# First normalisation computed in place in the accumulator, with the accumulator held until a tile is scaled, and its last root estimates ahead of some casts

## The chip, the cores and the metric

One core of a Trainium2 chip runs the whole block in one launch. The time is that of the device for one execution, in microseconds (us). Three executions of the kernel before took 1683.13, 1684.24 and 1685.01 us.

## The reference

A decoder block for 1024 tokens of 1024 features in float32. Two token mixers (a gated linear recurrence and a softmax attention with forget gates) are merged by gates and multiplied by `w_o`. What the change touches comes after that:

```
mix = merged @ w_o
h   = layer_norm(ALPHA * h + mix, ln1_g, ln1_b)          # the first normalisation behind the mixers
ff  = square(relu(h @ w_ff1)) @ w_ff2
ple = sigmoid(h @ w_pg) * (p @ w_p)
h   = layer_norm(ALPHA * h + ff + ple, ln2_g, ln2_b)
```

A layer_norm takes mean and variance of a token over its 1024 features, subtracts the mean, multiplies by 1/sqrt(variance + 1e-5) and by g, and adds b.

## The kernel before, in words

Every engine runs its own list of instructions in order; semaphores tie the lists together. A float32 product is made of three passes of TensorE over parts (a high part in fp32r and the rest, the "low part"), so weights and activations are split first: ScalarE (ACT) casts the high part, GpSimd (POOL) or VectorE (DVE) subtracts it from the original. A "page" is 128 x 1024 words of SBUF; a PSUM tensor (`dense0`, `dense1`, `mixA`, `mixB`) is 128 x 1024 words too.

The stretch around the change, from 887 to about 1005 us of the profile, turns features x tokens into tokens x features and back, token tile by token tile (t = 0 to 7, 128 tokens each):

- TensorE makes the products with `w_o` in two halves of tokens. In the second half, behind job m (m = 0 to 3), `turn_mix(m)` transposes tile m of the mix into `mixA` with eight 128x128 transposes. `turn_mix(t)` first waits for `r_done` to reach t: the sum of the tile before has been read out of `mixA`.
- VectorE adds ALPHA times the tile's old activations, which SyncE has loaded from DRAM (`h_scratch`) into one of three pages, takes the statistics (`norm_stats`: two bn_stats of 512 columns and an aggregate), and normalises (`norm_apply`): subtract the mean and multiply by g, wait for the estimate of the root, two small Newton steps (`newton`), multiply by the root and add b. All of this stands in the page `PG_R[t % 3]`; `h1_ready` counts the finished tiles.
- ScalarE makes the root estimates (`rstd_estimate(TT + t)`: a logarithm and an exponential of one column, with a wait for the tile's statistics in front) at fixed places of its own list.
- TensorE transposes the finished tile back into `mixB` (`turn_h1`). `turn_h1(t)` waits for `h1_ready` and for the readers of the tile before: `h1_low(t - 1)` for the early tiles, the last reader in `token_sums(t - 1)` (it counts `b_split`) for tiles above 4.
- ScalarE copies and casts the turned rows (`h1_high`, two instructions); VectorE takes low parts (`h1_low`) for tiles 0 to 3 and sums and low parts (`token_sums`) for 4 to 7. From tile 4 on POOL adds a sum (`token_sum`) and four low parts (`token_low`), between which stands ScalarE's cast `t_high`.
- Beside tiles 4 and 5 TensorE makes eight embedding products (`emb_job`, "pw"), which ScalarE takes out with `take_pw(m)`: it waits until the page's store of two products ago has landed, and it issues the store of the product before. The next products, `early_product(e, i)`, wait for all eight (`pw_ready`). Their weights for e = 2 and 3 are loaded by SyncE when the last stores have landed, and cast by ScalarE (`early_high`).
- Then comes a long sequence `SEQ` of products (pair q, kind i). POOL makes the weight sums (`weight_sum`) and their low parts (`sum_low`) for the kinds 5, 6, 3 and 7. These follow `token_low(5, ...)` in its list.

Of the kernel before, what the change touches and what calls it, by code (L numbers as in the profile page):

```python
# [17 lines left out]
ALU = mybir.AluOpType  # L18
# [6 lines left out]
TT = S // P  # L25
# [10 lines left out]
ALPHA = 2.0 ** 0.25  # L36
# [78 lines left out]
PG_R, PG_G1, PG_B1, PG_PTH, PG_PTL, PG_PRAW = (19, 20, 51), 21, 22, 23, 25, 19  # L115
# [122 lines left out]
def block_kernel(nc, x, p, ln0_g, ln0_b, w_in, hg_lb, hg_norm_g, fox_fb, w_a, w_b, w_o, ln1_g, ln1_b,  # L238
                 w_ff1, w_ff2, w_pg, w_p, ln2_g, ln2_b, c_ident, c_causal, c_masks,
                 h_scratch, c_scratch, pw_scratch, acc_scratch, act_scratch, out):  # L240
    with ExitStack() as ctx:
# [19 lines left out]
        def F(page, off=0, n=1024):  # L261
            t, at = f32_pages[page + off // 1024]
            return t[:, at + off % 1024:at + off % 1024 + n]

        def R(page, off=0, n=1024):
# [16 lines left out]
        mv = sb("mv", [P, 2, 2], F32)  # L282
# [9 lines left out]
        mixA = ctx.enter_context(nc.psum_tensor("mixA", [P, 2 * HALF], F32))  # L292
# [48 lines left out]
        mt_turned, r_done, h1_ready, h1_turned, h1_hi, h1_split = (  # L341
            sem("mt_turned"), sem("r_done"), sem("h1_ready"), sem("h1_turned"), sem("h1_hi"), sem("h1_split"))
# [83 lines left out]
        def done(eng, *name):  # L426

            eng.wait_ge(mm_done, JOB[name] + 1)
# [434 lines left out]
        def _(pe):  # L863
# [81 lines left out]
            for t in range(TT + 1):  # L945
                if t < TT:
                    dst = (mixA, mixB)[t % 2]
# [171 lines left out]
            def turn_mix(t):  # L1119
                pe.wait_ge(mix_ready, KD * (1 + t // 4))  # L1120
                if t:
                    pe.wait_ge(r_done, t)
                else:
                    pe.wait_ge(pe_split, 1)
                for k in range(KD):
                    ins = nc.tensor.transpose(mixA[:, k * P:(k + 1) * P], F(PG_MIX + k, t * P, P), ident[:, :])
                ins.then_inc(mt_turned, 1)
# [71 lines left out]
            def evicted(q, i):  # L1199

                if i == 1:
                    pe.wait_ge(cp_done, CP_N[q, i])
                else:
                    pe.wait_ge(cd_done, CD_N[q, i])

            for n, (q, i) in enumerate(SEQ):
                if i in SUMS:
                    pe.wait_ge(sum_split, SUM_N[q, i])
                else:
                    pe.wait_ge(raw_split, RAW_N[q, i])  # L1210
                if q == 0:
                    if i != 3:
                        pe.wait_ge(t_split, 8 + (5, 6, 7, 4).index(i) + 1)
                    pe.wait_ge(b_split, {5: 4, 6: 5, 3: 6, 7: 7, 4: 8}[i])
                if n < 2:
                    pe.wait_ge(r_done, TT)
                elif n < 4:
                    pe.wait_ge(b_split, 6)
                elif n < 8:
                    pe.wait_ge(early_out, n + 1)  # L1220
                else:
                    evicted(*SEQ[n - 8])
                seven(banks[(n + 4) % 8], SLOT[i], i).then_inc(prod_done, 1)
# [53 lines left out]
        def _(act):  # L1277
# [17 lines left out]
            def rstd_estimate(tile):  # L1295

                i = tile % 2
                act.wait_ge(var_ready, tile + 1)
                own_step(A(rstd[:, i, 0:1], mv[:, i, 1:2], ACT.Ln, bias=eps[:, 0:1]))
                A(rstd[:, i, 0:1], rstd[:, i, 0:1], ACT.Exp, scale=-0.5).then_inc(rs_est, 1)  # L1300
# [175 lines left out]
            for G in range(16 * NPAIR + 4):  # L1476
                if 1 <= G < 65:
                    g = G - 1
# [7 lines left out]
                if 1 <= G < 65:  # L1486
                    g = G - 1
# [3 lines left out]
                if 2 <= G < 66:  # L1491
                    g = G - 2
# [6 lines left out]
                if G >= 4 and G % 2 == 0:  # L1499
                    m = (G - 4) // 2  # L1500
# [35 lines left out]
            def h1_high(t):  # L1536
                cols = slice(t * P, (t + 1) * P)
                mixed = mixB[:, :].rearrange("q (k n) -> q k n", k=KD)
                act.wait_ge(h1_turned, t + 1)
                if t == TT - 1:  # L1540
                    act.wait_ge(t_sum, 11)
                nc.scalar.copy(x_raw[:, :, cols], mixed).then_inc(h1_raw, 1)
                if t < 4:
                    nc.scalar.copy(b_hi[:, :, cols], mixed).then_inc(h1_hi, 1)
                else:
                    act.wait_ge(h1_raw, t + 1)
                    nc.scalar.copy(b22_hi_all[:, :, (t - 4) * P:(t - 3) * P], x_raw[:, 4:8, cols]).then_inc(b22_hi, 1)
# [26 lines left out]
            def take_pw(m):  # L1574
                if m >= 2:
                    act.wait_ge(pw_stored[m % 2], 16 * (m // 2))
                scaled_copy(PW_STAGE[m % 2], pw_ready, 1.0, "pw", m)
                if m:
                    store_pw(m - 1)
# [9 lines left out]
            def early_take(e, i):  # L1589
                n = 2 * e + i - 1  # L1590
                act.wait_ge(prod_done, n + 1)
                if n == 0:
                    done(act, "pw", KD - 1)
                nc.scalar.copy(half(PG_P1E if i == 1 else PG_C11E, e), banks[n % 4]).then_inc(early_out, 1)
# [15 lines left out]
                nc.scalar.copy(as4(slot_half(q, i, False)), src).then_inc(s_hi, 1)  # L1610

            rstd_estimate(TT + 4)
            for m in range(4):
                take_pw(m)
            h1_high(4)
            rstd_estimate(TT + 5)
            early_high(0, 1)
            early_high(0, 2)
            take_pw(4)
            take_pw(5)  # L1620
            t_high(4)
            take_pw(6)
            take_pw(7)
            store_pw(7)
            h1_high(5)
            rstd_estimate(TT + 6)
            early_high(1, 1)
            early_high(1, 2)
            for i in (1, 2):
# [1 line left out]
                early_take(0, i)  # L1631
            t_high(5)
            early_take(1, 1)
            h1_high(6)
            early_take(1, 2)
            rstd_estimate(TT + 7)
            for i in (1, 2):
                early_high(3, i)
                early_take(2, i)
# [119 lines left out]
        def _(dve):  # L1759
            V = nc.vector  # L1760
            count = [0]

            def then(ins):

                count[0] += 1
                ins.then_inc(dve_step, 1)
                dve.wait_ge(dve_step, count[0])
# [5 lines left out]
            def norm_stats(src, i):  # L1773

                V.bn_stats(stats[:, i, 0, :], src[:, 0:HALF])
                then(V.bn_stats(stats[:, i, 1, :], src[:, HALF:]))
                V.bn_aggr(mv[:, i, :], stats[:, i, :, :]).then_inc(var_ready, 1)
# [8 lines left out]
                then(V.tensor_scalar(work, est, est, hv, ALU.mult, ALU.mult))  # L1786
                then(V.tensor_scalar(res, work, 1.5, est, ALU.add, ALU.mult))

            def norm_apply(dst, src, i, g, b, tile):

                res = rstd[:, i, 2:3]
                dve.wait_ge(var_ready, tile + 1)
                half_var(i)
                then(V.scalar_tensor_tensor(out=dst, in0=src, scalar=mv[:, i, 0:1], in1=g,
                                            op0=ALU.subtract, op1=ALU.mult))
                dve.wait_ge(rs_est, tile + 1)
                newton(i)
                return V.scalar_tensor_tensor(out=dst, in0=dst, scalar=res, in1=b,
                                              op0=ALU.mult, op1=ALU.add)

            def low_part(lo_all, hi_all, src, t):
# [193 lines left out]
            for G in range(16 * NPAIR + 4):  # L1995
                if 1 <= G < 65:
                    g = G - 1
# [4 lines left out]
                if G < 64:  # L2002
# [8 lines left out]
                    if G == 53:  # L2011
                        dve.wait_ge(qk_lo, NHG + 16)
                    V.tensor_tensor_reduce(out=F(score_page(G), 0, L), in0=mixA[:, 0:L],
                                           in1=F(PG_NEGC[hh % 2], 0, L), scale=1.0, scalar=-3.0e38,
                                           op0=ALU.add, op1=ALU.max,
# [3 lines left out]
                if 2 <= G < 66:  # L2019
                    g = G - 2  # L2020
# [9 lines left out]
                if G >= 5 and G % 2 == 1:  # L2030
                    m = (G - 5) // 2
# [11 lines left out]
            for k in range(8):  # L2043
                dve.wait_ge(y_hi, k + 1)
                src, hi, lo = ((F(PG_YA + k), PG_YAH[k], PG_YAL[k]) if k < 4
                               else (F(PG_YB[k - 4]), PG_YBH[k - 4], PG_YBL[k - 4]))
# [94 lines left out]
            for t in range(TT + 1):  # L2141
                if t == TT // 2:
                    h1_low(t - 2)
                    h1_low(t - 1)
                if t < TT:
                    r = F(PG_R[t % 3])
                    dve.wait_ge(hr_in[t % 3], 16 * (t // 3 + 1))
                    dve.wait_ge(mt_turned, t + 1)
                    V.scalar_tensor_tensor(out=r, in0=r, scalar=ALPHA, in1=mixA[:, :], op0=ALU.mult,
                                           op1=ALU.add).then_inc(r_done, 1)  # L2150
                    dve.wait_ge(r_done, t + 1)
                    norm_stats(r, t % 2)
                    norm_apply(r, r, t % 2, F(PG_G1), F(PG_B1), TT + t).then_inc(h1_ready, 1)
                if 2 <= t < 4:
                    h1_low(t - 2)
                elif t > 4:
                    if t == 6:
                        early_low(1, 1)
                        early_low(1, 2)
                    token_sums(t - 1)  # L2160
                if t == 5:
                    early_low(0, 1)
                    early_low(0, 2)
                elif t == 6:
                    early_low(2, 1)
                    early_low(2, 2)
                elif t == 7:
                    early_low(3, 1)
                    early_low(3, 2)
# [40 lines left out]
            for n, (q, i) in enumerate(SEQ):  # L2210
                if q < NPG:
                    dve.wait_ge(early_out, 2 * NPG)
                    p1, u5, u2 = half(PG_P1E, q), half(PG_U, 1), half(PG_U, 0)
                    dst = lambda c: pg_half(q, c)
                else:
                    p1, u5, u2 = half(PG_P1, q % 2), half(PG_U5, q % 2), half(PG_U2, q % 2)
                    dst = lambda c: sq_half(q, c)
# [106 lines left out]
            for w in range(LAST4):  # L2324
                h, i, d = FW[w]
# [97 lines left out]
```

## Time and profile before

| what | value |
|---|---|
| median of three executions | 1684.24 us |
| the profiled execution | 1683.45 us |
| its span in the trace | 1681.6 us |
| TensorE busy in the span | 96% |
| VectorE, ScalarE, GpSimd busy | 65%, 41%, 40% |
| mean granted TensorE clock | 0.993 |

The span runs from the first to the last instruction of the trace; 1.85 us of the execution's time lie outside it. Every start below is in microseconds of that span. A row of the timeline has start, duration, engine, source line, operation, tiles and shape; the square bracket is the idle time of the engine in front of it and what ended it. One row can merge several instructions (x8). Matmuls overlap in the pipe, so that durations add up to more than the distance between starts; the text uses distances.

### The profile page before, as it was taken

The numbers are of one execution on the slowest core, as the hardware profiler recorded it, in microseconds if no ns is written. First come the engines' busy times: TensorE is split into PE (matmuls) and PEld (weight loads), VectorE is DVE, ScalarE is ACT, GpSimd is POOL, SyncE is SP. The second block draws the span as 40 slices with busy tenths as digits, with TensorE's granted clock in tenths as the row PEclk, the third lists the DMA queues.
The fourth block names the chain that finished last, engine by engine and source line by source line (L and its number), as shares of the span: only waits on it lengthen the run. The fifth ranks groups of instructions, "written<-read, shape, count | busy, mean of one in ns | idle before, by whom it ended". The sixth has DMA issues, their size and how long they took to land.

```text
span 1681.6 us, 21300 instructions
## 1 busy us (share of the span) xinstructions
PE 1621.8 (96%) x8016; PEld 1358.2 (81%) x8016; DVE 1087.3 (65%) x1680; ACT 694.0 (41%) x1083; POOL 665.3 (40%) x470
## 2 busy tenths in 40 slices
PE   4999999999999999999999999999999999999997
PEld 3888888888888878878887878888888888888886
DVE  7649887734777620026606589987656679857977
ACT  2233544235888750021133453354455443433342
POOL 3132222151324243344445188666655513332334
PEclk9999999999999999999999999999999999999998
DMA  8121100111011121111234434555443498868672
GB/s 278 66 60 33 31 26 22 30 51 38 1 51 51 38 64 51 50 50 39 75 116 134 171 118 153 182 198 178 162 142 138 155 344 273 264 187 236 198 221 101
DMA packets 207925, 200.79 MB, mean 119 GB/s; under 512 B 8520, under 2 KB 178760, under 8 KB 205776
## 3 DMA queue, kind: packets, MB, share of 16 engines
q1 hardware_dynamic: 204656, 188.35, 36.0%
q10 hardware_dynamic: 3168, 11.08, 1.7%
q8 instruction: 65, 1.06, 0.3%
q14 instruction: 36, 0.29, 0.1%
HBM read 153.23 MB, written 46.17 MB: 119 GB/s over the span
## 4 chain that ended last, share of the span: by engine, by line
PE 83%; DVE 6%; ACT 3%; POOL 2%; issue 2%; DMA 2%; SPq 1%; ACTq 0%; DVEq 0%; POOLq 0%
PE dense L879 12%; PE dense L869 6%; PE dense L871 6%; PE dense L873 6%; PE dense L1169 3%; PE dense L1171 3%; PE dense L1170 3%; PE dense L1249 3%; PE dense L1251 3%; PE dense L1250 3%; PE mixA L991 2%; PE mixA L1169 2%; PE mixA L1171 2%; PE mixB L1171 2%; PE mixB L1169 2%
## 5 line engine op out<-in xcount | busy, mean ns | idle before, releaser
L879 PE MATMUL dense<-parts 128*128 128x512 f32 x1008 | 246.7, 396 | 1.3 <-ACT page L1327 1.3
L759 POOL CAST parts<-page 128x1024 fp32r<-128x1024 f32 x55 | 60.5, 1100 | 436.2 <-PE dense L873 214.8
L879 PEld LDWEIGHTS dense<-parts 128*128 128x128 f32 x1008 | 184.3, 188 | 36.8 <-POOL parts L762 1.5
L762 POOL TENSOR_TENSOR parts<-page,parts 128x512 fp32r<-128x512 f32 x134 | 192.0, 1453 | 45.1 <-ACT parts L1563 40.7
L869 PE MATMUL dense<-parts 128*128 128x512 f32 x544 | 191.0, 413 | 6.4 <-DVE page L1880 4.8
L871 PE MATMUL dense<-parts 128*128 128x512 f32 x544 | 179.7, 393 | 0.0
L873 PE MATMUL dense<-parts 128*128 128x512 f32 x544 | 179.0, 391 | 0.0
L843 POOL TENSOR_TENSOR parts<-page,parts 128x512 fp32r<-128x512 f32 x52 | 87.0, 1696 | 208.7 <-ACT parts L1683 208.7
L805 POOL TENSOR_TENSOR page<-page 128x512 f32<-128x512 f32 x80 | 122.4, 1530 | 65.7 <-PE dense L1171 25.8
L813 POOL TENSOR_TENSOR parts<-page,parts 128x512 fp32r<-128x512 f32 x80 | 115.7, 1448 | 50.6 <-ACT parts L1610 44.4
L873 PEld LDWEIGHTS dense<-parts 128*128 128x128 f32 x544 | 102.4, 188 | 22.8
L871 PEld LDWEIGHTS dense<-parts 128*128 128x128 f32 x544 | 102.4, 188 | 21.8
L1693 ACT CAST parts<-page 128x1024 fp32r<-128x1024 f32 x56 | 58.5, 1052 | 144.6 <-DVE page L2281 124.8
L869 PEld LDWEIGHTS dense<-parts 128*128 128x128 f32 x544 | 95.6, 190 | 24.6 <-issue 9.8
L1169 PE MATMUL dense<-parts 128*128 128x512 f32 x288 | 113.7, 395 | 0.8 <-issue 0.5
L1171 PE MATMUL dense<-parts 128*128 128x512 f32 x288 | 112.8, 392 | 0.0
L1170 PE MATMUL dense<-parts 128*128 128x512 f32 x288 | 112.8, 392 | 0.0
L1610 ACT CAST parts<-page 128x512 fp32r<-128x512 f32 x132 | 78.5, 614 | 70.6 <-POOL page L805 64.0
L2047 DVE TENSOR_TENSOR parts<-page,parts 128x1024 fp32r<-128x1024 f32 x8 | 12.9, 1673 | 135.2 <-ACT parts L1516 135.2
L738 POOL TENSOR_TENSOR parts<-page,parts 64x512 fp32r<-64x512 f32 x32 | 42.7, 1355 | 124.6 <-DVE parts L2040 107.2
L1249 PE MATMUL dense<-parts 128*128 128x512 f32 x224 | 87.4, 390 | 1.3 <-DVE parts L2206 1.3
L1251 PE MATMUL dense<-parts 128*128 128x512 f32 x224 | 87.2, 389 | 0.0
(248 smaller groups left out, 3902.0 us busy)
## 6 DMA issues: line engine op xcount, KB each, us to landing
page<-in_w_ff SPq DMA_DIRECT2D x104, 512.0 KB, 5.9
page<-act_scratch SPq DMA_DIRECT2D x56, 512.0 KB, 5.8
page<-in_w_in SPq DMA_DIRECT2D x90, 256.0 KB, 3.3
act_scratch<-page SPq DMA_DIRECT2D x16, 1024.0 KB, 3.9
act_scratch<-page SPq DMA_DIRECT2D x16, 768.0 KB, 7.2
page<-in_w_o SPq DMA_DIRECT2D x32, 256.0 KB, 3.2
h_scratch<-page ACTq DMA_DIRECT2D x8, 512.0 KB, 2.7
page<-c_scratch SPq DMA_DIRECT2D x8, 512.0 KB, 5.1
```

The costliest lines, as they stand in the source:

```text
L762: ins = nc.gpsimd.tensor_tensor(R(lo, at, HALF), F(raw_page(c), at, HALF), R(hi, at, HALF).bitcast(F32), ALU.subtract)
L805: PT(raw(i), a, b, op).then_inc(s_sum, 1)
L813: PT(slot_half(q, i, True), F(SLOT[i], HALF, HALF), slot_half(q, i, False).bitcast(F32), ALU.subtract).then_inc(sum_split, 1)
L869: mm(o, whi, x_, start=first, stop=False)
L871: mm(o, whi, x_, start=False, stop=False)
L873: ins = mm(o, wlo, x_, start=False, stop=last)
L879: ins = mm(o, wlo if n == 2 else whi, x_, start=first and n == 0, stop=last and n == 2)
L1169: mm(o, hi, x_part(i, k, False), start=k == 0, stop=False)
L1170: mm(o, hi, x_part(i, k, True), start=False, stop=False)
L1171: ins = mm(o, lo, x_part(i, k, False), start=False, stop=k == 3)
L1249: mm(o[:, cols], hi, xh, start=j == 0, stop=False)
L1251: ins = mm(o[:, cols], lo, xh, start=False, stop=j == 7)
```

## The change

Three edits. The sum, the centred tile and the statistics now stand in `mixA` itself, and only the last step writes the page; `turn_mix(t)` waits until the tile before is scaled (`h1_ready`) and no longer until it is summed (`r_done`); the estimates of tiles 5, 6 and 7 move forward in ScalarE's list: tile 5's from behind `h1_high(4)` to before `take_pw(3)`, tile 6's from behind `h1_high(5)` to before `take_pw(7)`, tile 7's from behind `early_take(1, 2)` to before `h1_high(6)`. No instruction is added or removed.

```diff
             def turn_mix(t):
                 if t:
-                    pe.wait_ge(r_done, t)
+                    pe.wait_ge(h1_ready, t)
...
                 if n < 2:
-                    pe.wait_ge(r_done, TT)
+                    pe.wait_ge(h1_ready, TT)
...
-            for m in range(4):
+            for m in range(3):
                 take_pw(m)
+            rstd_estimate(TT + 5)
+            take_pw(3)
             h1_high(4)
-            rstd_estimate(TT + 5)
...
             take_pw(6)
+            rstd_estimate(TT + 6)
             take_pw(7)
             store_pw(7)
             h1_high(5)
-            rstd_estimate(TT + 6)
...
             early_take(1, 1)
+            rstd_estimate(TT + 7)
             h1_high(6)
             early_take(1, 2)
-            rstd_estimate(TT + 7)
...
-            def norm_apply(dst, src, i, g, b, tile):
-
+            def norm_apply(dst, src, i, g, b, tile, mid=None):
+                mid = dst if mid is None else mid
...
-                then(V.scalar_tensor_tensor(out=dst, in0=src, scalar=mv[:, i, 0:1], in1=g,
+                then(V.scalar_tensor_tensor(out=mid, in0=src, scalar=mv[:, i, 0:1], in1=g,
...
-                return V.scalar_tensor_tensor(out=dst, in0=dst, scalar=res, in1=b,
+                return V.scalar_tensor_tensor(out=dst, in0=mid, scalar=res, in1=b,
...
-                    V.scalar_tensor_tensor(out=r, in0=r, scalar=ALPHA, in1=mixA[:, :], op0=ALU.mult,
+                    V.scalar_tensor_tensor(out=mixA[:, :], in0=r, scalar=ALPHA, in1=mixA[:, :], op0=ALU.mult,
                                            op1=ALU.add).then_inc(r_done, 1)
...
-                    norm_stats(r, t % 2)
-                    norm_apply(r, r, t % 2, F(PG_G1), F(PG_B1), TT + t).then_inc(h1_ready, 1)
+                    norm_stats(mixA[:, :], t % 2)
+                    norm_apply(r, mixA[:, :], t % 2, F(PG_G1), F(PG_B1), TT + t, mixA[:, :]).then_inc(h1_ready, 1)
```

## Rows read from the trace of the kernel before

**Rows 1.** The page, part 1: busy time, share, instructions.
```profile
PE 1621.8 (96%) x8016; PEld 1358.2 (81%) x8016; DVE 1087.3 (65%) x1680; ACT 694.0 (41%) x1083; POOL 665.3 (40%) x470
```

**Rows 2.** Timeline of PE: turns and the products behind them.
```profile
893.74 1.04 PE L1126 MATMUL mixA<-ident,page 128*128 128x128 f32 x8
...
907.79 1.06 PE L1126 MATMUL mixA<-ident,page 128*128 128x128 f32 x8 [1.19 <-DVE page L2149]
...
922.30 1.06 PE L1140 MATMUL mixB<-ident,page 128*128 128x128 f32 x8 [0.77 <-issue]
...
935.84 1.09 PE L1126 MATMUL mixA<-ident,page 128*128 128x128 f32 x8 [0.68 <-ACT page L1558]
942.26 1.04 PE L1126 MATMUL mixA<-ident,page 128*128 128x128 f32 x8
...
984.16 1.94 PE L1140 MATMUL mixB<-ident,page 128*128 128x128 f32 x8 [2.88 <-issue]
...
993.40 0.39 PE L1169 MATMUL mixA<-parts 128*128 128x512 f32 x1
...
1004.75 0.50 PE L1169 MATMUL dense<-parts 128*128 128x512 f32 x1 [0.31 <-POOL parts L813]
```

**Rows 3.** Timeline of DVE: tile 0's sum and last step, tile 2's sum.
```profile
892.04 1.22 DVE L2149 SCALAR_TENSOR_TENSOR page<-page,mixA 128x1024 f32<-128x1024 f32 x1 [17.71 <-DMA page<-h_scratch]
...
896.79 1.28 DVE L1798 SCALAR_TENSOR_TENSOR page<-page,rstd 128x1024 f32<-128x1024 f32 x1
...
906.42 1.22 DVE L2149 SCALAR_TENSOR_TENSOR page<-page,mixA 128x1024 f32<-128x1024 f32 x1 [2.39 <-DMA page<-h_scratch]
```

**Rows 4.** Timeline of DVE: tiles 5, 6 and 7.
```profile
951.98 0.27 DVE L1786 TENSOR_SCALAR rstd<-rstd 128x1 f32<-128x1 f32 x1 [4.39 <-ACT rstd L1300]
...
965.36 0.27 DVE L1786 TENSOR_SCALAR rstd<-rstd 128x1 f32<-128x1 f32 x1 [3.62 <-ACT rstd L1300]
...
975.07 1.74 DVE L1794 SCALAR_TENSOR_TENSOR page<-page,mv 128x1024 f32<-128x1024 f32 x1
978.55 0.27 DVE L1786 TENSOR_SCALAR rstd<-rstd 128x1 f32<-128x1 f32 x1 [1.75 <-ACT rstd L1300]
...
979.11 2.43 DVE L1798 SCALAR_TENSOR_TENSOR page<-page,rstd 128x1024 f32<-128x1024 f32 x1
```

**Rows 5.** By source line, whole kernel; duration is ns min/median/max.
```profile
L1794 DVE SCALAR_TENSOR_TENSOR page<-page,mv x16: 1274/1277/2684, 12.1 to 975.1; 128x1024 f32<-128x1024 f32 x16
L2306 DVE SCALAR_TENSOR_TENSOR dense<-dense,mv,page x4: 1293/1293/1293, 1647.8 to 1675.1; 128x1024 f32<-128x1024 f32 x4
L2314 DVE SCALAR_TENSOR_TENSOR page<-dense,rstd,page x4: 1283/1284/1284, 1650.3 to 1677.1; 128x1024 f32<-128x1024 f32 x4
```

**Rows 6.** Windows: stretch, its length, PE busy, granted clock, DMA.
```profile
297.70:300.60 2.90, 2.82 (x8) 0.50 0.41 120
...
983.70:990.20 6.50, 6.04 (x19) 0.50 0.42 131
```

**Rows 7.** Timeline of PE: another long wait, earlier.
```profile
297.78 1.19 PE L869 MATMUL dense<-parts 128*128 128x512 f32 x2 [4.77 <-DVE page L1880]
```

**Rows 8.** Timeline of ACT, 961 to 972 us.
```profile
961.74 1.02 ACT L1361 ACTIVATE page<-dense 128x1024 f32<-128x1024 f32 x1 [1.58 <-DMA pw_scratch<-page]
...
968.82 0.62 ACT L1587 CAST parts<-page 128x512 fp32r<-128x512 f32 x1 [2.53 <-DMA page<-in_w_pg]
...
971.20 1.92 ACT L1553 CAST parts<-page 128x2048 fp32r<-128x2048 f32 x1 [0.28 <-POOL page L769]
```

**Rows 9.** Timeline of POOL, 973 to 1005 us.
```profile
973.20 6.02 POOL L774 TENSOR_TENSOR parts<-page,parts 128x512 fp32r<-128x512 f32 x4 [2.08 <-ACT parts L1553]
...
980.63 2.05 POOL L805 TENSOR_TENSOR page<-page 128x512 f32<-128x512 f32 x1 [0.17 <-POOL page L805]
982.95 1.27 POOL L769 TENSOR_TENSOR page<-page 128x512 f32<-128x512 f32 x1 [0.28 <-DVE page L2107]
...
1003.14 1.55 POOL L813 TENSOR_TENSOR parts<-page,parts 128x512 fp32r<-128x512 f32 x1
```

## The prediction, made before the changed kernel ran

> **What bounds the kernel now.** I read the page's busy shares first: TensorE is busy 96% of the span [rows 1], so the time is the length of its list plus its few waits. I then listed those waits on its timeline. Between 887 and 1005 us, the stretch that the change touches, it waits 1.19, 0.77, 0.68, 2.88 and 0.31 us [rows 2]. After 1004.75 the table of waits gives it some 3 us up to the end, none tied to this stretch. So whatever shift TensorE has at 1004.75 is, nearly unchanged, the change of the whole time. Each wait there was traced to its releaser: the first is for the sum of tile 2 (907.64, from 906.42 plus 1.22) [rows 3]; the 0.77 is for `h1_low(1)`; the 2.88 is for `token_sums(6)`, which is late because tile 7 stood 1.75 us for its root and then ran beside POOL [rows 4]; the 0.31 is for POOL [rows 2]. Last I read the granted clock, because the 2.88 us wait has an after-effect: from 983.7 to 990.2 the clock is 0.50, that is 1.2 instead of 2.4 GHz [rows 6].
>
> **The arithmetic itself costs nothing.** The new forms stand in the trace already, on the result tiles. Centring PSUM to PSUM takes 1293 ns, scaling PSUM to page 1284 [rows 5], against 1277 for the page form. The statistics differ by under 5 ns. The sum now writes PSUM: between 1.22 as now and 1.29 like the centring. That is at most 0.1 us per tile, and I take 0. No instruction is added; the three moved estimates are 0.49 us of ScalarE each wherever they stand.
>
> The Trainium skill (Vector Engine (DVE) Microarchitecture Reference, section 7, Points that are easy to get wrong) states that this instruction halves its throughput with two SBUF sources that are not bf16. By that rule the two steps of each tile, now with one source in PSUM, would run in about half the time. The rows disagree: 1277 with two pages, 1293 and 1284 with one source in PSUM [rows 5].
>
> **One thing does get cheaper: sharing with POOL.** Where a step with two pages as sources meets a POOL operation, both stretch: tile 7's centring took 1.74 and its scaling 2.43 [rows 4] instead of 1.28, and POOL's four low parts took 6.02 and its sum 2.05 [rows 9] where the same instructions alone take about 1.28 each. The steps with one source in PSUM (the sum from `mixA`) stay at 1.21 to 1.22 also beside POOL, and I assume so for the new forms.
>
> **The new wait, tile by tile.** `turn_mix(t)` now waits for the scaled tile, and all of TensorE's list stands behind it.
> - Turn 1 stood at 893.74. Tile 0 is scaled at 896.79 + 1.28 = 898.07 [rows 3]; with 0.15 to release (907.64 to 907.79) the turn starts at 898.2: **+4.5 us**. Nothing hides it, since tile 0's start at 892.04 hangs on a transfer that the change doesn't touch [rows 3].
> - The clock. After 2.88 us of waiting the clock fell, and the turn and two products from 984.16 to 993.40 took 9.24 where a turn and the same amount of work take 6.4 [rows 2, 6]: 2.85 lost. After the 4.77 us wait at 297.78 the low clock lasted 2.9 us more [rows 6, 7]: 1.45 lost. The new wait of 4.5 lies between the two, so 1.4 to 2.9, and I take 2.2. Shift now **+6.7**.
> - Turn 2: tile 1 is turned at the low clock (2.4 us instead of 1.2 until its sum starts), then its 6.03 us on VectorE (892.04 to 898.07) end at about 906.7, as TensorE arrives at 906.8. No wait.
> - Turn 3: turn to sum 1.2 (935.84 to 937.05 for tile 4), 6.03, release 0.15: 7.4 us from turn to turn, where TensorE needs 6.4. So turn 3 waits 1.0, in place of the 1.19 of before: 906.8 + 7.4 = 914.2, **+6.4**.
> - The 0.77 us for `h1_low(1)` is absorbed: it ends near 925.5 and TensorE comes at 928: **+5.6**.
> - Turn 5: 935.84 to 942.26 is 6.4 and becomes 7.4 [rows 2]: **+6.6**. Turns 6 and 7 have VectorE's other work between and do not wait: tile 5 loses its wait of 4.39 and tile 6 its 3.62 [rows 4], so they are scaled before TensorE comes.
> - The moved estimates. Tile 5's is due when `take_pw(2)` is out, and holds up `take_pw(3)` by nothing, as that waits for a store. It leaves 0.44 us of ScalarE's list before `take_pw(4)`, so everything behind comes 0.44 sooner against TensorE: +6.15. Tile 6's falls into the 1.58 us for a store [rows 8]. Tile 7's may hold `h1_high(6)` by up to 0.7, which is not late, since `token_sums(6)` waits for the scaled tile 7 anyway. At the first early product TensorE stands at **+6.1**.
> - `turn_h1(7)`: TensorE arrives at 981.3 + 6.1 = 987.4. Tile 7 starts some 5.0 later than before (977.2, behind `early_low(2, 2)`, whose cast hangs on the weights of e = 2), runs 6.0 without the 1.75 wait and without POOL's stretch, and `token_sums(6)` ends 2.6 later, at 985.9. The 2.88 us are gone (+3.2), and with them the low clock, 2.85: TensorE reaches the first product of the sequence, 993.40 before, at **+0.35**.
>
> So on TensorE's own account the new stalls cost nearly what the old ones gave.
>
> **But POOL stays late.** POOL's list from 973.20 on is full to 1004.69 (20 operations, 0.8 us of gaps), and its end releases the product at 1004.75 [rows 2, 9]. It starts when ScalarE has cast tile 5's sums (971.20), which stands behind the cast at 968.82, which waited for weights loaded after the last store [rows 8], and that store follows `take_pw(7)`: this chain is in step with TensorE at +6.1, less the 0.28 that the cast had waited for POOL (+5.8). POOL gets back what tile 7 took: 6.02 - 5.1 = 0.9, 2.05 - 1.28 = 0.8, and its 0.28 wait for VectorE [rows 9]: 2.0. Hence 5.8 - 2.0 = **+3.8** at 1004.75, a new row of waits of some 3.5 us in total in the first five products (before, POOL was ahead by 3.9 at the second and 1.3 to 1.5 at the third and fourth). After that TensorE has slack of about 2.8 us against POOL again and the shift stays.
>
> Sum: 1683.45 + 3.8 = 1687.25 for the profiled execution; it is 0.8 below the median, so for the median 1684.24 + 3.8 = **1688.0 us**. Unknowns: the clock's loss (1.4 to 2.9, of which about half reaches turn 3, since the 7.4 us chain takes it up), POOL's relief (0.3, if VectorE's other work stretches it as much at its new place, to 3), transfers that move by up to 1 us. The forecast's own range is 1685.7 to 1690.2.
>
> **Rivals.**
> - *POOL isn't the bound, and time stays (0.20).* If POOL's relief is above 5 us, or its start is not tied to the last store, TensorE's own +0.35 decides: 1684.6. For it: nearly 20 of POOL's operations are stretched by VectorE and only two of the stretching steps are counted above. Against: the others keep two page sources. It decides as soon as POOL's shift falls below 0.7.
> - *A second fall of the clock (0.14).* The new waits for POOL are split over three products, the longest about 1.9 us. If one grows to 2.5 or more, as the 2.88 did, another 1.4 to 2.9 are lost: 1690 to 1691. Against: waits up to 1.19 in this stretch left the clock at 1.00.
> - *No fall of the clock at turn 1 and POOL in step (0.08).* Without the 2.2, turn 3 is at +4.9, the early products at +4.6, the sequence at -1.1, POOL at about +2.3: 1686.5; only with POOL out of the way as well does it come to 1683.1.
> - *The two steps take half the time (0.02), the mechanism that the Trainium skill's sentence above would give.* A chain 1.3 us shorter: turn 1 at +3.2, turns 3 and 5 without waits, early products about +2.6, sequence -3.2, POOL +0.5: 1684.7.
> - The forecast itself: 0.56.
>
> **How the numbers follow.** No change means within 0.2%, 3.4 us, about what a measurement of this kernel can tell. The forecast sits just over that line at +3.8, so of its 0.56 I count 0.34 as slower and 0.22 as the same. The second fall is slower (0.14); the POOL rival, the missing fall and the halved steps are the same (0.26) with 0.04 for faster, when several gains meet. Slower 0.48, same 0.48, faster 0.04. Range: from 1683.6 (below the POOL rival) to 1691.0 (the second fall).
>
> **What would show it.** Right: turn 1 with about 4.4 us in front released by L1798, the clock at 0.50 behind it; waits of about 1 us before turns 3 and 5; no wait at `turn_h1(7)` and the clock at 1.00 through 983 to 993; waits for POOL of 1 to 2 us in the first products of the sequence; L1794 and L1798 at 1.28 to 1.30 also for tile 7. Wrong: POOL's low parts of tile 5 starting before 977, a wait at `turn_h1(7)` that stays, or steps in PSUM that stretch beside POOL.

## The result, and the profile after

| | before | changed |
|---|---|---|
| median, first comparison | 1683.13 us (5 runs) | 1689.52 us (5 runs) |
| ratio, 95% interval | 1 | 1.0033 [1.002, 1.0047] |
| median, a later comparison | 1684.81 us (23 runs) | 1690.15 us (10 runs) |
| ratio, 95% interval | 1 | 1.0029 [1.002, 1.0038] |
| span of the profiled execution | 1681.6 us | 1687.4 us |

The changed kernel is slower by 0.2 to 0.5%, some 5 us (the medians differ by 6.4 and 5.3). Forecast was 3.8 us more, a median of 1688.0 us, with a range of 1683.6 to 1691.0.

TensorE's timeline after, the rows that answer to [rows 2]. In these cuts of the profile, `...` marks rows left out.

```profile
898.61 1.94 PE L1126 MATMUL mixA<-ident,page 128*128 128x128 f32 x8 [4.31 <-DVE page L1799]
907.14 1.03 PE L1126 MATMUL mixA<-ident,page 128*128 128x128 f32 x8
914.50 1.06 PE L1126 MATMUL mixA<-ident,page 128*128 128x128 f32 x8 [0.87 <-DVE page L1799]
...
949.04 1.06 PE L1126 MATMUL mixA<-ident,page 128*128 128x128 f32 x8 [0.84 <-DVE page L1799]
...
987.71 1.03 PE L1140 MATMUL mixB<-ident,page 128*128 128x128 f32 x8
...
994.58 0.47 PE L1169 MATMUL mixA<-parts 128*128 128x512 f32 x1 [0.38 <-DVE parts L2099]
...
998.89 0.50 PE L1169 MATMUL mixA<-parts 128*128 128x512 f32 x1 [1.33 <-POOL parts L813]
...
1003.06 0.50 PE L1169 MATMUL mixB<-parts 128*128 128x512 f32 x1 [1.15 <-POOL parts L813]
...
1010.41 0.50 PE L1169 MATMUL dense<-parts 128*128 128x512 f32 x1 [1.38 <-POOL parts L813]
```

The long wait has changed place: 4.31 us at turn 1, then 0.87 and 0.84 at turns 3 and 5, none at `turn_h1(7)`, and a new row of waits for GpSimd at the end. Its clock (windows: stretch, length, PE busy, granted clock, DMA), against [rows 6]:

```profile
898.60:903.10 4.50, 4.49 (x15) 0.50 0.48 131
903.10:907.00 3.90, 3.90 (x19) 1.00 0.33 118
...
981.00:990.00 9.00, 9.00 (x50) 1.00 0.00 1
```

Starts of different executions can't be compared to a tenth: turn 0 stands at 887.41 in the trace before, 887.78 after, and between 886.9 and 889.9 in the experiments. That comes from work in front of this stretch, of which the edits touch nothing but the issue of one transfer (the early load, at 881.78 instead of 887.37). So the measure used below is the **distance** from the start of turn 0 to the start of the product of pair 1, kind 5 (1004.75 before): 1004.75 - 887.41 = 117.34 before, 1010.41 - 887.78 = **122.63** after, 5.29 more. The 0.37 in front and 0.1 behind make up the span's 5.8. Behind that product TensorE's waits are the same in both traces, 3.2 us in total. Two executions of the changed kernel differ by 0.55 us in this distance (122.63 and 122.08), so differences below some 0.6 between two single executions are not called shown here.

VectorE's instructions by source line after (ns min/median/max), against [rows 5]:

```profile
L1795 DVE SCALAR_TENSOR_TENSOR mixA<-mixA,mv,page x8: 1281/1283/1283, 895.3 to 980.3; 128x1024 f32<-128x1024 f32 x8
...
L1799 DVE SCALAR_TENSOR_TENSOR page<-mixA,rstd,page x8: 1282/1284/1285, 897.2 to 982.2; 128x1024 f32<-128x1024 f32 x8
...
L1776 DVE BATCH_NORM_STATS2 stats<-mixA x8: 698/698/699, 893.7 to 978.7; 128x6 f32<-128x512 f32 x8
```

The first two rows are the centring and the scaling: 1283 and 1284 ns with hardly any spread, also at tile 7 (1.74 and 2.43 us before [rows 4]); the sum takes 1.23, 0.01 more. GpSimd's timeline after, against [rows 9]:

```profile
979.18 5.04 POOL L774 TENSOR_TENSOR parts<-page,parts 128x512 fp32r<-128x512 f32 x4 [3.20 <-ACT parts L1553]
984.18 1.28 POOL L805 TENSOR_TENSOR page<-page 128x512 f32<-128x512 f32 x1
985.63 1.29 POOL L805 TENSOR_TENSOR page<-page 128x512 f32<-128x512 f32 x1 [0.17 <-POOL page L805]
986.88 1.74 POOL L769 TENSOR_TENSOR page<-page 128x512 f32<-128x512 f32 x1
990.70 1.82 POOL L813 TENSOR_TENSOR parts<-page,parts 128x512 fp32r<-128x512 f32 x1 [2.08 <-ACT parts L1610]
...
1008.82 1.54 POOL L813 TENSOR_TENSOR parts<-page,parts 128x512 fp32r<-128x512 f32 x1
```

The four low parts fell from 6.02 to 5.04 and the sum from 2.05 to 1.29, as forecast. The next operation, `token_sum(6)` (986.88), took 1.74 instead of 1.27. But the fifth row has a wait that was not there before and was not forecast: 2.08 us for ScalarE's cast of the first weight sum. ScalarE's timeline says why:

```profile
985.24 0.62 ACT L1587 CAST parts<-page 128x512 fp32r<-128x512 f32 x1 [0.66 <-PE dense L1171]
...
987.96 0.62 ACT L1587 CAST parts<-page 128x512 fp32r<-128x512 f32 x1 [1.62 <-PE dense L1171]
...
990.01 0.62 ACT L1610 CAST parts<-page 128x512 fp32r<-128x512 f32 x1
```

The cast (L1610) stands behind `early_high(3, 2)` (987.96), which waits until TensorE has finished an early product; TensorE is 6 us late there, so the cast is too (102.2 us behind turn 0 instead of 96.0). The trace before had shown how little room there was, here its cast on ScalarE and the GpSimd operation that reads it:

```profile
983.43 0.61 ACT L1610 CAST parts<-page 128x512 fp32r<-128x512 f32 x1
```

```profile
984.18 1.71 POOL L813 TENSOR_TENSOR parts<-page,parts 128x512 fp32r<-128x512 f32 x1
```

The cast ended at 984.04, 0.14 us before GpSimd came to it.

### The profile page after: what moved, and what is told of

It reads as the page before. It is cut to its first block, busy times and chain, and to the rows that moved or that the text cites. A ratio compares the mean times of both kernels' runs of the same rounds, so it can differ in the third digit from the quotient of the medians.

```text
span 1687.4 us, 21300 instructions
## 1 busy us (share of the span) xinstructions
PE 1622.6 (96%) x8016; PEld 1357.6 (80%) x8016; DVE 1084.4 (64%) x1680; ACT 694.5 (41%) x1083; POOL 659.2 (39%) x470
## 4 chain that ended last, share of the span: by engine, by line
PE 83%; DVE 8%; issue 3%; ACT 2%; POOL 2%; DMA 1%; SPq 1%; DVEq 0%; ACTq 0%; POOLq 0%
PE dense L879 12%; PE dense L869 6%; PE dense L871 6%; PE dense L873 6%; PE dense L1169 3%; PE dense L1171 3%; PE dense L1170 3%; PE dense L1249 3%; PE dense L1250 3%; PE dense L1251 3%; PE mixA L991 2%; PE mixA L1169 2%; PE mixB L1171 2%; PE mixA L1171 2%; PE mixA L1170 2%
## 5 line engine op out<-in xcount | busy, mean ns | idle before, releaser
L1610 ACT CAST parts<-page 128x512 fp32r<-128x512 f32 x132 | 78.5, 614 | 75.9 <-POOL page L805 66.8
```

## The experiments

The rival explanations, as the expectations name them. **A**: the wait costs (stall, low clock, two short stalls), and GpSimd's list, started late behind TensorE, sets what of it reaches the end. **B**: operands in PSUM cost time. **C**: only TensorE's own account of stalls counts, GpSimd doesn't. All ratios are to the kernel before on the same chip, with 95% intervals; the medians come from four comparisons, in which the kernel before stood at 1683.13, 1684.07, 1684.18 and 1684.81 us, and are less comparable with one another. A distance is that of one profiled execution.

| run | distance, us | median, us | ratio |
|---|---|---|---|
| before | 117.34 | | 1 |
| changed | 122.63 | 1689.52 | 1.0033 [1.002, 1.0047] |
| the same again | 122.08 | 1690.15 | 1.0029 [1.002, 1.0038] |
| wait alone | 123.86 | 1690.88 | 1.0043 [1.0028, 1.0058] |
| wait and in place, no estimates moved | 122.94 | 1689.24 | 1.003 [1.0019, 1.0041] |
| estimates alone | 116.84 | 1683.69 | 0.9999 [0.9989, 1.0008] |
| changed, cast ahead | 121.43 | 1688.46 | 1.0029 [1.0017, 1.004] |
| changed, early load | 118.03 | 1684.48 | 1.0003 [0.9993, 1.0013] |
| changed, cast ahead and early load | 116.36 | 1683.22 | 0.9995 [0.9983, 1.0007] |
| hybrid: only tiles 3, 5, 6, 7 held | 116.00 | 1682.51 | 0.999 [0.9981, 0.9999] |
| hybrid, cast ahead | 114.86 | 1681.07 | 0.9984 [0.9974, 0.9993] |
| hybrid, cast ahead, early load | 112.27 | 1680.39 | 0.9971 [0.9961, 0.9981] |
| all in the page, estimates, cast, load | 113.95 | 1681.08 | 0.9974 [0.9963, 0.9985] |

**The wait alone.**

```diff
-                    pe.wait_ge(r_done, t)
+                    pe.wait_ge(h1_ready, t)
...
-                    pe.wait_ge(r_done, TT)
+                    pe.wait_ge(h1_ready, TT)
```

> The kernel before with only the wait moved: turn_mix(t) waits for the scaled tile; the arithmetic stays in the page, the estimates stay where they were. Theory A (the wait costs, and GpSimd's list passes it on): turns 1, 3 and 5 stand as in the changed kernel (about 4.4, 0.9 and 0.9 us of waiting, clock at 0.50 behind the first), a wait of 1 to 2 us stays at turn_h1(7) because tile 7's root estimate is late, and the span is 6 to 8 us above before, a little more than the changed kernel's 5.8. Theory B (operands in PSUM cost the time): within 1 us of before. Theory C (only TensorE's own account counts, GpSimd doesn't): about 2 us above before.

Measured: distance +6.52, with 4.42, 1.00 and 0.82 us at turns 1, 3 and 5. TensorE at `turn_h1(7)`, and GpSimd's sum beside tile 7:

```profile
989.60 1.06 PE L1140 MATMUL mixB<-ident,page 128*128 128x128 f32 x8 [1.70 <-issue]
```

```profile
985.82 2.31 POOL L805 TENSOR_TENSOR page<-page 128x512 f32<-128x512 f32 x1
```

As A has it. The whole loss, and more (6.52 against 5.29), is there without one operand moved to PSUM: B falls. The 1.70 us wait left the clock at 1.00.

**In place and wait, estimates at their old places.** The changed kernel, its three estimates back where they stood before.

> The changed kernel with the three estimates back at their old places: in-place arithmetic and the longer wait alone. Distances are from turn 0 to the product of pair 1, kind 5 (117.3 us before, 122.6 in the changed kernel, 123.9 with the wait alone). Theory A: the wait alone less GpSimd's relief around tile 7, so 122.4 to 123.4, with a wait of 1 to 2 us left at turn_h1(7). Theory B (operands in PSUM cost something): over 124.

Measured: 122.94, and 1.74 us of waiting left at `turn_h1(7)`. With the wait alone at 123.86 and the whole change at 122.63, the parts are: the wait +6.5, the in-place form -0.9, the estimates -0.3. The repeated run of the changed kernel gave 122.08, so the last of these lies within what executions differ by, and the times tell none of the last two apart (the ratios' intervals overlap). GpSimd's rows show where the -0.9 comes from: up to the end of `token_sum(6)` its list is 1.6 us shorter than with the wait alone (the four low parts take 5.03 instead of 6.02, the sum beside tile 7 1.30 instead of 2.31), and then it waits 1.04 for the same cast of the first weight sum, a wait that the run with the wait alone doesn't have.

**The estimates alone.**

> The kernel before with only the three estimates moved. Theory A: VectorE's waits of 4.39, 3.62 and 1.75 us go, turn_h1(7) waits under 1 us instead of 2.88 and the clock stays at 1.00, but GpSimd's list gains only what ScalarE's list loses in front of it, 0.4 us, so the time falls by 0.3 to 1.2 us. Theory C (TensorE's own account): it falls by 2.9 + 2.85 = 5.7 us.

Measured: -0.50, and no difference in time. TensorE's timeline:

```profile
981.16 1.04 PE L1140 MATMUL mixB<-ident,page 128*128 128x128 f32 x8
...
992.59 0.50 PE L1169 MATMUL mixA<-parts 128*128 128x512 f32 x1 [1.34 <-POOL parts L813]
...
996.76 0.50 PE L1169 MATMUL mixB<-parts 128*128 128x512 f32 x1 [1.12 <-POOL parts L813]
...
1004.11 0.50 PE L1169 MATMUL dense<-parts 128*128 128x512 f32 x1 [1.38 <-POOL parts L813]
```

And GpSimd's four low parts beside tile 7:

```profile
972.78 7.06 POOL L774 TENSOR_TENSOR parts<-page,parts 128x512 fp32r<-128x512 f32 x4 [2.94 <-ACT parts L1553]
```

This is the clearest of the runs. The largest stall of the stretch is gone and its low clock with it; TensorE is 5.0 us ahead at the first product of the sequence (101.01 behind turn 0 instead of 105.99), and 16 us later it has handed nearly all of it back in waits for GpSimd. C falls: it had said 5.7 us. A wait of TensorE is worth only what the list that binds behind it lets through. That list did not get shorter here either: tile 7 no longer waits for its root, so both its page steps now fall beside the four low parts, which take 7.06 us instead of 6.02.

**The cast of the first weight sum ahead.**

```diff
+            def first_high():
+                act.wait_ge(s_sum, SUM_N[0, 5])
+                nc.scalar.copy(as4(slot_half(0, 5, False)), as4(F(SLOT[5], HALF, HALF))).then_inc(h05, 1)
...
+            first_high()
             for i in (1, 2):
                 early_high(3, i)
                 early_take(2, i)
...
             last_high(6, 1)
-            weight_high(0, 5)
```

The lines left out give this cast a semaphore of its own (`h05`), for which GpSimd's first `sum_low` then waits, and take it out of the count of the others.

> The changed kernel with ScalarE's cast of the first weight sum, weight_high(0, 5), ahead of early_high(3, 1) instead of behind early_high(3, 2). In the changed kernel GpSimd waits 2.08 us for that cast. Theory A: that wait falls below 0.5 us, the waits of TensorE for GpSimd in the first products shrink by as much, and the span falls by 1.5 to 2.1 us to about 1685.5. Theory C: the span stays at 1687.4 within 0.5 us.

Measured: the wait is gone, GpSimd goes on at once:

```profile
988.38 1.73 POOL L770 TENSOR_TENSOR page<-page 128x512 f32<-128x512 f32 x1
990.08 1.75 POOL L814 TENSOR_TENSOR parts<-page,parts 128x512 fp32r<-128x512 f32 x1
```

Distance 122.63 to 121.43, 1.2 less and not the 1.5 to 2.1 expected. GpSimd's list had begun 0.5 later in this execution (91.9 us behind turn 0 instead of 91.4), and the operations behind `token_sum(6)` took 0.4 more. The span hardly moved (1687.2), because turn 0 itself stood 1.0 us later (888.75), and in the times it doesn't show: ratio 1.0029 for both. By the span, the measure that the expectation names, the run thus came out as C says, and only the distance speaks for A. (The late start of GpSimd's list has a cause of its own: in this execution ScalarE's cast in front of it waited for the weights of e = 2 until 976.68.) Two more pairs of runs below repeat the distance: 116.00 to 114.86 in the hybrid and 118.03 to 116.36 with the early load, 1.1 and 1.7 less, with GpSimd's waits of 2.05 and 1.70 for the cast gone each time. So by distance, in three pairs of executions, the cast is worth 1.1 to 1.7 us, and the gap to the forecast is 1.5; the times of each pair have overlapping intervals and don't show it.

**The early load.**

```diff
                 t = c - (C_O + 13)
-                if 0 <= t < TT:
+                if 0 <= t + 1 < 3:
+                    sp.wait_ge(pe_turned, 2)
+                    sp.dma_start(F(PG_R[t + 1]), h_scratch[t + 1]).then_inc(hr_in[t + 1], 16)
+                if 3 <= t < TT:
```

> The changed kernel with the old activations of tiles 0, 1 and 2 loaded one weight chunk earlier (some 5 us). Theory A: tile 0 is summed as soon as it is turned, turn 1 waits about 1 us instead of 4.3, the clock stays at 1.00, turns 1, 2, 3 and 5 wait 0.8 to 1.1 us each, TensorE stands 1.5 to 2.5 us behind before at the early products instead of 6, and the distance from turn 0 to the product (1, 5) falls from 122.6 to 117.8 to 119: 3.6 to 4.8 us less. If the clock were not part of the price, the gain would be the 3.3 us of the wait less what turns 2 and 3 take back, 2 us or less.

Measured: 118.03, so 4.60 us less. TensorE's turns 1 and 2:

```profile
894.65 1.06 PE L1129 MATMUL mixA<-ident,page 128*128 128x128 f32 x8 [0.87 <-DVE page L1802]
902.04 1.06 PE L1129 MATMUL mixA<-ident,page 128*128 128x128 f32 x8 [0.86 <-DVE page L1802]
```

There are four even waits of 0.84 to 0.87 (turns 1, 2, 3, 5), and the clock is at 1.00 throughout 888 to 908. The stall at turn 1 shrank by 3.4 and a new one at turn 2 took 0.9 back; the gain is larger than the 2.6 left of that, as the low clock is gone too. This one the times show as well: ratio 1.0003 [0.9993, 1.0013], and 1.0033 or 1.0029 without the early load. Much of the price hung on one transfer: in the kernel before, tile 0's sum starts 4.6 us behind its turn (887.41 to 892.04), here 1.2.

**The hybrid.** Tiles whose turn behind them comes late enough anyway are held and done in place; the others stay in the page.

```diff
+HELD = (3, 5, 6, 7)
...
-                    pe.wait_ge(h1_ready, t)
+                    pe.wait_ge(h1_ready if t - 1 in HELD else r_done, t)
...
+                    x_ = mixA[:, :] if t in HELD else r
```

> The changed kernel, but only tiles 3, 5, 6 and 7 in place and held; tiles 0, 1, 2 and 4 in the page with TensorE waiting for the sum alone, as before. Theory A: no wait at turn 1, turn 3 back at 1.2 us, none at turn 5; no wait at turn_h1(7), clock at 1.00; GpSimd's list starts and runs 1 to 2 us ahead of before and sets the gain: 1 to 2.5 us below before. Theory C: 5.7 to 6.5 us below before. If the in-place form itself costs, it is at or above before.

Measured: 116.00, 1.3 below before, ratio 0.999. TensorE has no wait at turns 1, 5 and `turn_h1(7)`; at turn 3 it waits 1.77 us for the sum of tile 2, whose load came late, and not the expected 1.2. GpSimd waits 2.05 us for the same cast as in the changed kernel, and TensorE for GpSimd: 5.8 us ahead of before at the first product of the sequence (100.17), it is 1.3 ahead at the end. A again, and not C's 5.7 to 6.5. (The span of this execution, 1682.4, is above before's all the same: a wait of 0.32 us for VectorE at 1401.78 before is 2.29 at 1402.58 here, far behind the stretch.)

**The hybrid with the cast ahead.**

> The hybrid (tiles 3, 5, 6 and 7 in place and held) with the cast of the first weight sum ahead of early_high(3, 1). Theory A: GpSimd's wait of 2.05 us for that cast goes, as in the changed kernel, where it gave 1.2 us of distance; so 114.6 to 115.2 against 116.0 of the hybrid, and a time of about 2.5 us below before. If GpSimd were no longer the bound in the hybrid, the distance stays at 116.0.

Measured: 114.86, as expected; ratio 0.9984. Three more runs answer what is left: this one with the early load, the same moves with everything in the page, and the same moves with all tiles held.

> The same with the old activations of tiles 0 to 2 loaded one chunk earlier. Theory A: TensorE's wait of 1.2 to 1.8 us at turn 3, which is for tile 2's load, goes and everything behind moves up by as much, GpSimd's list too: distance 112.8 to 113.8, time 3.5 to 4.5 us below before. If the gain ends at some other list, it shows as a wait at turn_h1(0) to (2) or for an earlier weight chunk.

> All the moves of the best version (estimates, the cast ahead, the early load) with the arithmetic of every tile in the page and TensorE waiting for the sum alone. It tells what the in-place form itself is worth there (112.3 us from turn 0 to the product (1, 5) with tiles 3, 5, 6 and 7 in place). Theory A: in place gives GpSimd 0.9 us at tile 7 and more at its sums, so 113.2 to 114.5 here. If GpSimd's relief is worth nothing: 112.3.

> The changed kernel, all tiles held, with the cast ahead and the early load. Theory A: the distance adds up from the single steps: 122.6 - 4.6 - 1.2 = 116.8 us, against 117.3 before, so a time within 1 us of before: four waits of 0.9 us at turns 1, 2, 3 and 5 eat what the in-place form gives. If the steps overlap, 117.5 to 118.

Measured, in this order: 112.27, 113.95 and 116.36. The first lies 0.5 below its expectation, the other two agree with theirs. In the first TensorE still waits for GpSimd:

```profile
991.78 0.50 PE L1174 MATMUL mixB<-parts 128*128 128x512 f32 x1 [0.35 <-POOL parts L818]
...
999.13 0.50 PE L1174 MATMUL dense<-parts 128*128 128x512 f32 x1 [1.38 <-POOL parts L818]
```

This version beats both kernels, by 0.3% against before. How much of it is the in-place form the times don't say: 0.9971 [0.9961, 0.9981] with it and 0.9974 [0.9963, 0.9985] without; only the distance is 1.7 us shorter, on one profiled execution each. GpSimd's rows show where these 1.7 arise, here its four low parts beside tile 7 in the first and in the second:

```profile
969.57 5.04 POOL L779 TENSOR_TENSOR parts<-page,parts 128x512 fp32r<-128x512 f32 x4 [3.20 <-ACT parts L1558]
```

```profile
972.34 7.05 POOL L778 TENSOR_TENSOR parts<-page,parts 128x512 fp32r<-128x512 f32 x4 [2.94 <-ACT parts L1557]
```

What carries that version is the load, the cast and the estimates together; no run has one of the first two alone in the kernel before.

**The changed kernel again.**

> The changed kernel once more, beside the others on one chip: distance 122.6 within 0.3 us, ratio to before 1.003.

Measured: ratio 1.0029, distance 122.08, 0.55 shorter and so outside the 0.3 expected. The reason stands in its clock (windows as above):

```profile
898.00:899.00 1.00, 0.89 (x9) 1.00 0.00 0
899.00:900.00 1.00, 1.00 (x5) 0.60 0.00 0
900.00:901.00 1.00, 1.00 (x4) 0.50 0.23 67
```

Behind the same wait (4.25 us) the clock fell only at about 899, after the turn had started at 898.11, and from turn 1 to turn 2 it took 7.98 us instead of 8.53.

## Why the prediction was right, point by point

The mechanism held at nearly every step: the wait, its clock and the two short waits, their cancelling on TensorE's own account, and GpSimd as what remains. One term was too favourable by 1.5 us.

- **Turn 1, +4.5 us**: 4.31 measured, plus what the matmuls in front overlap. From turn 0 to turn 1 it is 10.83 instead of 6.33: +4.50.
- **The clock, 2.2 of 1.4 to 2.9**: turn 1 to turn 2 took 8.53 against 6.35 undisturbed, 2.18; 1.6 in the repeated run, and 2.2, 2.4 and 2.2 in the three other runs with this wait (wait alone, no estimates moved, cast ahead). The range was right. That 2.2 was met to a tenth is partly luck: it was a value between two other waits, and one and the same wait gives 1.6 or 2.2.
- **Turns 3 and 5, 1.0 each**: 0.87 and 0.84 of idle time; from turn 4 to turn 5 7.42 against 6.42, +1.0.
- **The 0.77 for `h1_low(1)` absorbed**: right, `turn_h1(2)` has no wait.
- **`turn_h1(7)` without its wait and the clock at 1.00**: right. TensorE's own account at the first product: 994.58 - 887.78 = 106.80 against 993.40 - 887.41 = 105.99, +0.81 where +0.35 was forecast; most of the difference is the 0.38 for VectorE's low part (L2099).
- **The arithmetic at nothing**: right; with the same wait, in place is 0.9 us shorter in distance than in the page, not longer.
- **GpSimd's start +5.8, relief 2.0**: its start is 91.40 behind turn 0 instead of 85.79, +5.6. The chain to it is in step with TensorE as forecast, but the weights are only one of two inputs that come together there: ScalarE's cast in front of GpSimd's list (968.82 before, 975.18 after) was released by the weights before, by TensorE's first early product after, and by the weights in the repeated run. At the end of `token_sum(6)` GpSimd is at 100.84 against 96.81, +4.0, a relief of 1.6: until there the sum of +3.8 nearly holds. The estimates alone show that GpSimd is the bound, which the prediction had only argued.
- **The term that was mis-sized**: "POOL gets back what tile 7 took ... Hence 5.8 - 2.0 = +3.8 at 1004.75". The relief was measured where it arises and carried on to the end of the list, without asking whether the next input would be there for a GpSimd that is 2 us earlier. It wasn't: the first weight sum's cast hangs on TensorE's late early product, and GpSimd waited 2.08 for it; in the trace before the cast had been ready 0.14 before it was needed. The operations behind it then took 0.8 less than before, so the account is 4.0 + 2.1 - 0.8 = +5.3 instead of +3.8. Moving that cast gave 1.2 back.
- **The moved estimates**: they take away VectorE's waits of 4.39, 3.62 and 1.75 as forecast, and are worth 0.3 to 0.5 us of distance, within what executions differ by, and no difference in time.
- The half rate that the Trainium skill (Vector Engine (DVE) Microarchitecture Reference, section 7, Points that are easy to get wrong) states for this instruction with two SBUF sources that are not bf16 doesn't show here: 1277 ns with two pages, 1283 with one source in PSUM. The rival of the halved steps falls by these two durations.
- One outcome doesn't test the chances. "The same" had 0.48 because the forecast of +3.8 stood just over its line of 3.4; the one overlooked wait went to the slow side, away from that line. Without it the distance was +4.1 (cast ahead). That the change came out well past the line is thus in part luck.

## What to carry to other kernels

Holding an accumulator until a tile is finished puts the whole chain of that tile between two turns. The next turn waits for what the chain is longer than the work between them: here 7.4 us against 6.4, and 4.5 plus the clock where the tile's input came late. Hold only the tiles that have the room, or bring the input forward first. When a stall is removed, look up at once which list binds next, and when one list gets faster, check each input it will then ask for earlier: a relief counts only as far as the next thing that is late.

## What the runs showed of the hardware

- Where a VectorE step with two sources in SBUF met GpSimd, one of the two or both were stretched: the step from 1.28 to 1.74 and 2.43 us at tile 7, four GpSimd operations from 5.04 to 6.02, and to 7.06 where both steps of the tile fell beside them. With one source in PSUM none of VectorE's 16 steps was stretched (1281 to 1285 ns; seven of them ran beside GpSimd for over 1.1 us), and GpSimd's four took 5.04. In place in PSUM is thus a way of freeing GpSimd, worth 0.9 us of distance with the estimates at their old places and 1.7 with estimates, cast and load moved, in single executions; the times don't tell it.
- The clock's answer to one and the same wait differs between executions: with 4.31 us it fell within the wait (1.00 over 894 to 896, 0.57 over 896 to 898) and stayed at 0.50 until 903.1, with 4.25 us it fell only after the wait was over. Waits of up to 1.77 us in this stretch (the longest at turn 3 of the hybrid) left it at 1.00; the 2.88 us before brought it to 0.50.
